# Separate PSUM rings in the projection phase, a rotation one item later, one chain for the rope tables, and another order of weights and values

## The edit

The bank ring can now be split by `use`: in the projection phase the products (QG) turn in banks 0 to 3 and everything else in banks 4 to 7. The rotation of an item (QR) is given out three items after its product instead of two. The values of stages 0 and 1 are made in stages 2 and 3 in layer 0, and in stages 0 and 3 in layer 1. The adaLN groups 8 to 23 move from all four stages to stages 1 to 3. The angles of all four stages are computed at once, 32 partitions for each stage (the rows of frequencies repeat every 32), then written to DRAM four times each and loaded as tables. The first squares come ahead of the tables; weights are asked for in order of use, `qb` and `vb` from within stage 0, and the blocks of x behind `kb`, `qb` and `vb`. QG and UP go through their eight blocks from 7 down to 0, in the order in which the normalisation makes them, with one wait for each block.

```diff
--- before.py
+++ after.py
@@ -70,8 +70,12 @@
     def __init__(self):
         self.count = [0] * 12
         self.latest = [None] * 8
-        self.ring = list(range(8))
-        self.at = 0
+        self.rings = {'all': list(range(8))}
+        self.at = {}
+
+    def use(self, **rings):
+        self.rings = rings
+        self.at = {}
 
     def _turn(self, key, banks):
         before = sorted({self.latest[b] for b in banks if self.latest[b] is not None})
@@ -80,10 +84,11 @@
             self.latest[b] = (key, self.count[key])
         return Turn(key, self.count[key], banks[0], before)
 
-    def one(self):
-        b = self.ring[self.at % len(self.ring)]
-        self.at += 1
-        return self._turn(b, [b])
+    def one(self, which='all'):
+        ring = self.rings[which if which in self.rings else 'all']
+        at = self.at.get(id(ring), 0)
+        self.at[id(ring)] = at + 1
+        return self._turn(ring[at % len(ring)], [ring[at % len(ring)]])
 
     def pair(self, i):
         return self._turn(8 + i, [2 * i, 2 * i + 1])
@@ -109,15 +114,16 @@
     def norm_sum(l, w, s):
         st = add('NM', l=l, w=w, s=s, t=pb.one())
         norms[l, w, s] = st['n']
+        named['sums'] = st['t']
 
     def norm_square(l, w, s, j):
-        add('NS', l=l, w=w, s=s, j=j, x=named.get(('x', l, w, s)), old=named.get(('keys', l)) if w == 2 else None)
+        add('NS', l=l, w=w, s=s, j=j, x=named.get(('x', l, w, s)), sums=named.get('sums'), old=named.get(('keys', l)) if w == 2 else None)
 
     def norm_apply(l, w, s, j):
         add('NA', l=l, w=w, s=s, j=j, i=norms[l, w, s])
 
     def item(l, s, what, p):
-        it = dict(l=l, s=s, what=what, p=p, i=len(items), t=pb.one(), norm=norms[l, 1, s])
+        it = dict(l=l, s=s, what=what, p=p, i=len(items), t=pb.one('items'), norm=norms[l, 1, s])
         items.append(it)
         add('QG', l=l, it=it)
         named['item', l, s, what, p] = it
@@ -149,20 +155,22 @@
         add('AL', l=l, g=g, ring=ring, t=old['t'] if old else first)
 
     def phase_a(l):
-        prev = [None, None]
+        pb.use(items=[0, 1, 2, 3], all=[4, 5, 6, 7])
+        prev = [None, None, None]
         for s in range(NS):
             if s > 1:
                 add('CS', l=l, s=s, old=named['item', l, s - 2, 'qb', 3])
             seq = [('ka', 0)] + [('kb', p) for p in range(4)] + [('qa', p) for p in range(4)] + [('qb', p) for p in range(4)]
-            vt = iter([v for tq in range(4) for v in values_list(l, s, tq)]) if s < 2 else iter(())
+            vs = {2: 0, 3: 1}.get(s) if l == 0 else {0: 0, 3: 1}.get(s)
+            vt = iter(()) if vs is None else iter([v for tq in range(4) for v in values_list(l, vs, tq)])
             for j, (what, p) in enumerate(seq):
                 it = item(l, s, what, p)
                 next_v(vt)
                 if prev[0] is not None:
                     item_scale(l, prev[0])
-                    if prev[1] is not None:
-                        rope(l, prev[1])
-                prev = [it, prev[0]]
+                if prev[2] is not None:
+                    rope(l, prev[2])
+                prev = [it, prev[0], prev[1]]
                 if s < 3 and (l == 0 or s > 0):
                     if j < 8:
                         norm_square(l, 1, s + 1, j)
@@ -173,11 +181,20 @@
                         norm_apply(l, 1, s + 1, 6 - 2 * (j - 9))
                 if j == 7:
                     add('KM', l=l, s=s, it=named['item', l, s, 'kb', 3])
-                if l == 0 and j % 3 == 1 and j < 12:
-                    g = 8 + s * 4 + j // 3
-                    ada(0, g, 2)
+                if l == 0 and s == 0:
+                    if j == 1:
+                        add('WL', l=0, what='qb')
+                    if j == 4:
+                        add('WL', l=0, what='vb')
+                    if j in (7, 9):
+                        ada_load(0, 8 + j // 9, 2)
+                if l == 0 and s > 0 and j % 2:
+                    g = 8 + (s - 1) * 6 + j // 2
+                    if g < 24:
+                        ada(0, g, 2)
                     if g + 2 < 24:
                         ada_load(0, g + 2, 2)
+        rope(l, prev[2])
         item_scale(l, prev[0])
         rope(l, prev[1])
         rope(l, prev[0])
@@ -304,18 +321,16 @@
     add('XL', s=0)
     for g in range(8):
         ada_load(0, g, 8)
+    for j in range(8):
+        norm_square(0, 1, 0, j)
     add('RT')
-    for w in ('kva', 'kb', 'vb', 'qa', 'qb'):
-        add('WL', l=0, what=w)
+    for w, g in (('kva', 3), ('kb', 5), ('qa', 7)):
+        add('WL', l=0, what=w, behind=g)
     for s in range(1, 4):
         add('XL', s=s)
-    for j in range(8):
-        norm_square(0, 1, 0, j)
     norm_sum(0, 1, 0)
     for g in range(8):
         ada(0, g, 8)
-    for g in (8, 9):
-        ada_load(0, g, 2)
     for j in range(7, -1, -1):
         norm_apply(0, 1, 0, j)
 
...
@@ -652,10 +669,10 @@
                     it = p['it']
                     t = it['t']
                     begin(t)
-                    once(norm_done, 8 * (it['norm'] + 1))
                     once(w_in['kva' if it['what'] == 'ka' else it['what']], 16 * (p['l'] + 1))
-                    for j in range(8):
-                        ins = e.matmul(bank(t), q_weight(it, j), h_of(it['s'], j), start=j == 0, stop=j == 7)
+                    for j in range(7, -1, -1):
+                        once(norm_done, 8 * it['norm'] + 8 - j)
+                        ins = e.matmul(bank(t), q_weight(it, j), h_of(it['s'], j), start=j == 7, stop=j == 0)
                     ins.then_inc(ps_full[t.key], 1)
                 elif k == 'QB':
                     i = p['it']['i']
...
@@ -798,10 +815,8 @@
                     e.activation(out=silc, in_=cin, func=AF.Silu).then_inc(silu_done, 1)
                     e.activation(out=esink, in_=esink, func=AF.Exp).then_inc(silu_done, 1)
                 elif k == 'RT':
-                    for s in range(NS):
-                        e.wait_ge(rope_ready, s + 1)
-                        cs = table(s) if s < 2 else f32(KV + (s - 2) * 4096, 1024)
-                        e.activation(out=cs, in_=cs, func=AF.Sin).then_inc(rope_done, 1)
+                    e.wait_ge(rope_ready, 1)
+                    e.activation(out=angles, in_=angles, func=AF.Sin).then_inc(rope_done, 1)
                 elif k == 'NS':
                     if p['j'] % 2:
                         if p['x'] is None:
@@ -898,27 +913,22 @@
                 elif k == 'RT':
                     xa, ca = f32(RW + 57344, 512), f32(RW + 59392, 512)
                     ci = sbi[:, (RW + 61440) // 4:(RW + 61440) // 4 + 512]
-                    pos = sbi[:, (KV + 20480) // 4:(KV + 20480) // 4 + 2048]
                     two_pi = float(2 * np.pi)
-                    e.wait_ge(pos_in, 16)
-                    for s in range(NS):
-                        cs = table(s) if s < 2 else f32(KV + (s - 2) * 4096, 1024)
-                        cos, sin = cs[:, 0:512], cs[:, 512:1024]
-                        chain(e.tensor_copy(out=xa, in_=pos[:, s * 512:s * 512 + 512]))
...
-                        e.scalar_tensor_tensor(out=cos, in0=ca, scalar=-two_pi, in1=cos, op0=ALU.mult,
-                                               op1=ALU.add).then_inc(rope_ready, 1)
-                        e.wait_ge(rope_ready, s + 1)
+                    cos, sin = angles[:, 0:512], angles[:, 512:1024]
+                    e.wait_ge(pos_in, 64)
+                    chain(e.tensor_copy(out=xa, in_=pos))
+                    chain(e.tensor_scalar(out=xa, in0=xa, scalar1=invf, scalar2=None, op0=ALU.mult))
...
+                    e.scalar_tensor_tensor(out=cos, in0=ca, scalar=-two_pi, in1=cos, op0=ALU.mult, op1=ALU.add).then_inc(rope_ready, 1)
+                    e.wait_ge(rope_ready, 1)
                 elif k == 'AD':
                     l, c0 = p['l'], p['g'] * 2
                     e.wait_ge(ps_full[t.key], t.n)
@@ -950,15 +960,13 @@
                     e.scalar_tensor_tensor(out=q_x(i), in0=bank(it['t']), scalar=vec(it['l'], GAIN[it['what']], 1), in1=q_r(i),
                                            op0=ALU.mult, op1=ALU.mult).then_inc(ps_free[it['t'].key], 1)
                     if i == 0:
-                        e.wait_ge(rope_kept, 64)
+                        e.wait_ge(rope_kept, 256)
                 elif k == 'QR':
                     it = p['it']
                     i = it['i']
                     e.wait_ge(ps_full[t.key], t.n)
-                    if it['what'] == 'ka' and (it['l'] or it['s'] > 1):
-                        e.wait_ge(table_in[it['s'] % 2], 16 * (it['s'] // 2 + 2 * it['l']))
-                    elif it['what'] == 'ka':
-                        e.wait_ge(rope_done, it['s'] + 1)
+                    if it['what'] == 'ka':
+                        e.wait_ge(table_in[it['s'] % 2], 16 * (it['s'] // 2 + 1 + 2 * it['l']))
                     e.tensor_tensor(out=q_r(i), in0=bank(t), in1=table(it['s'])[:, 512:1024],
```

(59 more changed lines are left out.)

## The program it belongs to

```python
D_MODEL, BATCH, SEQ, DEPTH, HEAD_DIM = 1024, 8, 2048, 2, 64
SWA_Q_HEADS, SWA_KV_HEADS, SWA_WINDOW = 8, 2, 128
MOBA_HEADS, MOBA_BLOCK, MOBA_TOPK = 8, 256, 3
...
def hybrid_layer(x, c, positions, g_mix, g_mlp, w_ada, b_ada, w_in, qn_swa, kn_swa,
                 qn_moba, kn_moba, sinks, w_o_swa, w_o_moba, w_out, w_up, w_down):
    mod = jax.nn.silu(c) @ w_ada + b_ada
    sh1, sc1, gt1, sh2, sc2, gt2 = jnp.split(mod, 6, axis=-1)
    h = adaln(rms_norm(x, g_mix), sh1, sc1)       # h * (1 + scale) + shift
    q_a, k_a, v_a, q_b, k_b, v_b, gate_a, gate_b = jnp.split(h @ w_in, IN_OFFSETS, axis=-1)
    ...
    # every q and k: per head of 64, rms_norm, then rope: [x1*cos - x2*sin, x2*cos + x1*sin]
    y_a = swa_attention(q_a, k_a, v_a, sinks) @ w_o_swa       # window 128
    y_b = moba_attention(q_b, k_b, v_b) @ w_o_moba            # own block and the best 3 past blocks
    mixed = jax.nn.sigmoid(gate_a) * y_a + jax.nn.sigmoid(gate_b) * y_b
    x = x + gt1[:, None, :] * (mixed @ w_out)
    h = adaln(rms_norm(x, g_mlp), sh2, sc2)
    u = jnp.square(jax.nn.relu(h @ w_up))
    x = x + gt2[:, None, :] * (u @ w_down)
    return x
```

## Where the time went without the edit

| | |
|---|---|
| median of the runs | 2730.38 us (2727.95 the lowest, 3023.1 the highest) |
| the profiled execution: its own time, its span | 2728.46 us, 2726.1 us |
| PE, DVE, ACT, POOL busy | 2200.0 us (81%), 1147.1 us (42%), 1078.0 us (40%), 254.9 us (9%) |
| chain that ended last | PE 67%, ACT 11%, DVE 10%, issue 8%, DMA 3% |
| 0 to 100 us | DMA share 0.91 to 1.04, PE busy 16.6 us |
| 100 to 400 us | PE busy 182.3 us, granted clock 0.77 to 0.87 |
| 1500 to 1700 us | PE busy 127.2 us, DVE 132.0 us, granted clock 0.83 to 0.85 |

### Its profile

How to read it: one execution, slowest core, us unless ns; L and a number is a source line. 1 busy time by engine, 2 the same in 40 slices (tenths; PEclk the granted TensorE clock), 3 DMA queues, 4 the chain that set the end, 5 groups by cost and what they waited for, 6 DMA issues and landing times.

```text
span 2726.0 us, 34300 instructions; the slowest of 8 cores (2713.7 to 2726.1 us)
## 1 busy us (share of the span) xinstructions
PE 2200.0 (81%) x11134; PEld 864.9 (32%) x11348; DVE 1147.1 (42%) x1900; ACT 1078.0 (40%) x1552; POOL 254.9 (9%) x279
## 2 busy tenths in 40 slices
PE   0455577879799959999997666787978999999999
PEld 0122222222122424444443222222222234444444
DVE  4254663242322534444455567334232145444444
ACT  2233455545466531111133455554545664111111
POOL 2122320000000110000011333000000011000000
PEclk9778888989799979999999888898978999999999
DMA  9611235000000471625231000420000018030202
GB/s 191 145 31 24 39 53 87 4 29 1 31 1 20 87 126 32 101 39 93 54 94 62 8 8 3 84 39 31 1 32 1 1 35 151 1 62 10 53 20 105
DMA packets 21195, 135.66 MB, mean 50 GB/s; under 512 B 2976, under 2 KB 3104, under 8 KB 11296
## 3 DMA queue, kind: packets, MB, share of 16 engines
q0 software_dynamic: 15408, 85.14, 18.9%
q1 hardware_dynamic: 5616, 48.32, 4.8%
HBM read 199.70 MB, written 18.87 MB: 80 GB/s over the span
## 4 chain that ended last, share of the span: by engine, by line
PE 67%; ACT 11%; DVE 10%; issue 8%; DMA 3%; DVEq 0%; ACTq 0%; SPq 0%; POOL 0%; another core or an unknown queue 0%; POOLq 0%
PE PS L787 16%; PE PS L778 15%; PE PS L749 8%; PE PS L736 4%; PE PS L658 4%; PE PS L768 4%; PE PS L758 3%; DMA SB<-w_ada 3%; PE PS L739 3%; PE PS L717 2%; ACT SB L857 2%; PE PS L714 2%; PE PS L683 2%; ACT SB L840 1%; ACT SB L842 1%
## 5 line engine op out<-in xcount | busy, mean ns | idle before, releaser
L857 ACT ACTIVATE SB<-PS 128x1024 bf16<-128x1024 f32 (+3 forms) x382 | 347.3, 914 | 302.7 <-PE PS L717 253.5
L778 PE MATMUL PS<-SB 128*128 128x512 bf16 x1998 | 447.9, 380 | 3.1 <-issue 0.2
L787 PE MATMUL PS<-SB 128*128 128x512 bf16 x2010 | 444.9, 379 | 2.0
L880 ACT ACTIVATE SB<-PS 128x512 f32<-128x512 f32 x256 | 152.4, 597 | 659.0 <-PE PS L778 656.5
L658 PE MATMUL PS<-SB 128*128 128x512 bf16 x811 | 235.9, 439 | 128.0 <-DVE SB L950 65.3
L1060 DVE SCALAR_TENSOR_TENSOR SB<-PS,SB 128x512 bf16<-128x512 f32 x256 | 176.3, 691 | 281.7 <-ACT SB L880 281.6
L1065 DVE SCALAR_TENSOR_TENSOR SB<-PS,SB 128x512 f32<-128x512 f32 x256 | 192.1, 751 | 218.8 <-PE PS L787 218.8
L787 PEld LDWEIGHTS PS<-SB 128*128 128x128 bf16 x2048 | 200.5, 98 | 241.5
L778 PEld LDWEIGHTS PS<-SB 128*128 128x128 bf16 x2048 | 198.7, 98 | 237.3 <-issue 1.9
L749 PE MATMUL PS<-SB 128*128 128x512 bf16 x988 | 264.7, 396 | 8.3 <-issue 4.0
L736 PE MATMUL PS<-SB 128*64 128x512 bf16 (+3 forms) x764 | 156.5, 405 | 137.4 <-DVE SB L1028 74.2
(11 more groups left out here) (102 smaller groups left out, 2120.1 us busy)
## 6 DMA issues: line engine op xcount, KB each, us to landing
SB<-w_ada POOLq DMA_DIRECT2D x48, 512.0 KB, 5.2
SB<-x SPq DMA_DIRECT2D x8, 2048.0 KB, 15.1
SB<-w_up POOLq DMA_DIRECT2D x16, 1024.0 KB, 16.5
SB<-w_dn POOLq DMA_DIRECT2D x16, 1024.0 KB, 26.3
SB<-w_g POOLq DMA_DIRECT2D x8, 1024.0 KB, 18.5
xsp<-SB SPq DMA_DIRECT2D x4, 2048.0 KB, 7.7
SB<-xsp SPq DMA_DIRECT2D x4, 2048.0 KB, 7.9
out<-SB SPq DMA_DIRECT2D x3, 2048.0 KB, 6.4
```

The source lines that it names most:

```text
L778: ins = e.matmul(bank(t), b16(mlp_at('up', g, f // 4) + (q * 512 + (f % 4) * 128) * 2, 128), h2_of(p['s'], q), start=q == 0, stop=q == 7)
L787: ins = e.matmul(bank(t), b16(mlp_at('dn', g, j // 4) + (f * 512 + (j % 4) * 128) * 2, 128), u_of(p['q'], f), start=f == 0, stop=f == 7)
L857: e.activation(out=to, in_=of, func=AF.Exp, scale=SCALE).then_inc(ps_free[t.key], 1)
L880: e.activation(out=msq[i % 2], in_=bank(t), func=AF.Square).then_inc(mlp_squared, 1)
```

## Forecast, written ahead of the run

It took a loop of waits over one shared ring of eight PSUM banks to bound the projection phases, with no engine full. Terms: 77 + 18 + 5 - 5 - 5 = 90 us, so 2640 us, range 2600 to 2682.

## On the chip

Run time went down by 4.4%.

The changed kernel takes 2609.52 us (median of 4 runs, 2607.45 to 2611.68) against 2729.17 us before (the middle of 2727.95 and 2730.38), so it is 120 us shorter. The ratio is 0.9562 with a 95% interval of 0.9539 to 0.9585: 4.4% faster. The profiled executions span 2726.1 us and 2605.8 us, so 120.3 us are to be found. The forecast had 90.

A forecast was written before the change was run, and what follows sets the result against it.

The forecast's parts named there:

- three stages of nine items that lose their values: Projection phases: items there fall from 6.6 us to a bare 3.3 us, 27 x 3.3 = 89 us gained.
- the one that keeps them: Projection phases: the fourth stage, of eight items, gains 2.1 us for each item, 17 us.
- the start: Kernel start: one chain and later adaLN groups free the Sin table step and TensorE's w_ada wait; counted at 18 us.
- a bare item: Projection phases after the change: an item without values takes 3.3 us, against 4.5 us with values, limited by TensorE.
- the price of what the later stages receive: Three stages that receive values lose about 8 x 1.2 us each, 29 us; adaLN work and further waits counted besides.
- more adaLN work: Later stages of layer 0: the adaLN work added there takes back some 5 us.
- further waits: An allowance of 5 us kept for waits not otherwise counted.
- the order of blocks: Products that follow the normalisation block by block give about 5 us over all stages.
- The second block of x stops ACT at the start: Kernel start: this load now goes behind the kb weights and will stop ACT; the start is counted at 18 us.
- The loop with the normalisation stays: Projection items with interleaved normalisation: the loop between DVE and ACT, 6.75 us per item, remains.
- The strongest way to no gain: DVE and ACT hold items near 5.5 us, moved values cost their gain: about 40 us remain, 2690 us; within 2%, 0.13.

## Review

### Why the prediction was right in its mechanism and too low in its size

The main cause of the 120 us is the split of the PSUM banks. With the split and the later rotation alone put on the kernel before (products in four banks of their own, everything else in the other four, the rotation one item later), it took 2639.9 us against 2725.6 us, 86 us faster. With the split taken out of the changed kernel (one ring of eight again, all else kept) it took 2704.3 us instead of 2609.5. The rotation put back to two items behind its product cost 6 us by the medians, so it is a small part. The loop was: a product takes the bank of the product two items back, which DVE's scaling frees last, and that scaling waits for a sum of squares that TensorE does only behind the product between them. With the shared ring, items with values stood 6.6 us apart. With the split they stand 3.25 us apart in stage 0 of layer 1 (3.3 to 3.7 us in the other stages with values), and TensorE is busy there for 29.4 of 29.6 us, where it was busy for 31.4 of 44.1 us.

The Trainium skill, on the page "Perfetto Trace Analysis", section "Matmuls", says that independent groups of matmuls should rotate through different PSUM banks, so that ACT and DVE empty one while the next is computed. The traces agree, and add that the number of banks is not enough: eight banks in one rotation with four users per item gave 6.6 us per item, and the same eight in two rotations gave 3.25 to 3.7.

Point by point (a stretch runs from one stage's first key means, which DVE makes after the eighth item, to those of the next stage):

- **The gains were sized rightly in sum.** The forecast had 89 us for three stages of nine items that lose their values, 17 us for the one that keeps them, and 18 us for the start, 124 us in all. The four stretches that hold them gave 47.8, 33.3, 14.0 and 28.6 us, 124 us, where the terms make 47.7, 29.7, 17 and 29.7. That is partly luck, since the prices beneath were off and cancelled: I took a bare item at 3.3 us and one with values at 4.5, and they measured 2.58 and 3.25 to 3.7. Against that, values go with eight items of a stage and I counted nine in three of them, and the first items of a stage had not been 6.6 us apart (in stage 0 of layer 1 the scalings stood 2.4 and 4.9 us apart at first).
- **The step that failed is the price of what the later stages receive.** These are stages 2 and 3 of layer 0 and stage 3 of layer 1. I took 29 us for values in them, 5 us for more adaLN work and 5 us for further waits, less 5 us for the order of blocks: 34 us net. The three stages became 0.8, 3.8 and 2.6 us longer, 7.2 us in all, and this is 27 of the 30 us by which the forecast gain of 90 us was too small. There were three reasons. First, with the split in place the moves cost these stages 7.9, 7.9 and 7.2 us, 23 us for values and adaLN together instead of 34, since the step from a bare item to one with values was over-priced. Second, the split also made these stages 9 us shorter when they had no values (66.1 to 61.6, 63.7 to 61.1 and 61.6 to 59.7 us), for which I had counted nothing. Third, the rest of the change gave them 6.8 us, nearly all of it by the order of blocks: with the blocks forward again they were 3.0, 1.4 and 2.0 us longer. 23.0 - 9.0 - 6.8 = 7.2.
- **Values and adaLN groups moved: a small gain, and mostly at the start.** With the split already there, the moves took the kernel from 2639.9 to 2624.4 us. The first key means came 24.8 us earlier: the second item no longer waits for a load of w_ada, which held TensorE until 98.8 us in the kernel before, and the stage has no values. No run separates the two.
- **The order of blocks.** I counted 5 us. With the blocks forward again the kernel took 2616.1 us, 7 us more by the medians (the intervals overlap), and the five stages behind an interleaved normalisation were together 7 to 11 us longer.
- **The second block of x stops ACT at the start: right in effect, wrong in the reason.** ACT stands 18.6 us until the block lands at 77 us. I put it down to the wait for the kb weights. The block was asked for at 63.7 us because SyncE goes through its list in order and waited there until the table writes had landed, at 62.7 us. Asked for ahead of them, it brought the first key means 4.3 to 6.0 us forward on the eight cores; then the tables, loaded at 73 us, were the last to come.
- **The loop with the normalisation stays.** It was forecast at 6.75 us per item and measured 6.74. It is what a stage still loses most by: 58.3 us for 13 items with it and 39.2 us without it, in layer 1.
- **The strongest way to no gain did not come about.** It had every item held near 5.5 us by DVE and ACT in order. With the split, items with values ran at 3.25 to 3.7 us, and bare items at 2.58 us in layer 1, as they already had (2.61).

### What to carry to other kernels

Before counting PSUM banks, write down which release each step waits for when all users share one rotation: the bank that comes round may belong to the slowest user, and its release may hang on work behind the very step that waits. Giving the long-lived user a rotation of its own broke the loop here with the same eight banks, and no stage became longer by it. When work is moved out of a stage bound by a loop, price it at its destination by the busy time of the engine that it fills there. Here a stage's values are four products of 1.73 us and four of 0.45 us on TensorE, 8.7 us as an estimate, and with adaLN groups in two of the three stages the moves cost 7.2 to 7.9 us each. And look at every stage for what the broken loop gives it, not only at those that were slowest.

### What was not expected

- One wait in the list of the engine that asks for transfers made a big load late: SyncE waited until 16 writes of 128 KB had landed, at 62.7 us, before it asked for the 2 MB block of x behind them, though the block did not need them. The block itself took only 13.5 us.
- TensorE's granted clock rose when the gaps closed: in stage 0 of layer 1 it was 0.92 on average with gaps, between the levels 1.2 and 2.4 GHz, and 1.00 with the engine full. Part of the 14.5 us won in that stretch (44.1 to 29.6 us) is this: one matmul of a product took 426 ns on average before and 379 ns after, and TensorE was busy for 31.39 us and then for 29.44 us, with no less work in it. In stage 1 of layer 1 of the kernel before, products of eight matmuls took 3.15 to 3.40 us and 1.90 us in turn, where in stage 0 of layer 1 of the changed kernel they take 1.73 us:

```profile
1518.91 3.40 PE PS L658 x8
...
1527.19 1.90 PE PS L658 x8
```
